# Splitting the branch projection of a hybrid decoder layer by token batch, with its second half behind the first output product

## The edit

- ya is split by batch. For batch 0 it is one `grouped` product for each chunk, before the output product of batch 0. For batch 1 it takes the places that the output product of batch 1 had, behind the output product of batch 0; the ya tiles of the ring are given back only then. The gating, merging, copying and output product of batch 1 come later still: the gating is in the midst of `retrieve(0)`, the merging behind the query product of round 1 and the output product around the scores of round 1.
- The gla product is made by batch too (`gate_product`), so that `tha` has the layout of `grouped`. `mgt` is laid out by batch. VectorE copies batch 0, ScalarE batch 1.
- `merge_pool` does for each batch four matmuls that move 64 columns of the identity, where four with 128 columns served both batches. It stands ahead of the last chunk of ya; `merge_branch` moves 128 columns, twice for each batch.
- Four glb tiles go from fill 3 to fill 5: `GLB_FILL` = (0, 0, 0, 0, 2, C). With that the order of the stream changes.
- `multiplier(0)` and `(1)` and `recurrence(0)` and `(1)` move ahead, from behind `gates_of(1)` to before and between the convolutions of chunks 4 and 5. `recurrence(2)` goes ahead of `conv(7)`, and the gating of branch b ahead of `recurrence(7)`.
- `LATE_BUFS` = 3: gather 5 waits for `o_done` 2. `weighted(0)`'s row vectors are made after the second output product, as before, and ScalarE copies them after the exponential of round 0.

```diff
-LATE_BUFS = 2
+LATE_BUFS = 3
-GLB_FILL = (0, 0, 0, 4, 6, C)
+GLB_FILL = (0, 0, 0, 0, 2, C)
...
+            def gate_product(k):
+                pe.wait_ge(*ring_full(("gla", k)))
+                for b in range(2):
+                    last = grouped(GLA_BANK, own_rows(k)[:, b * BATCH:(b + 1) * BATCH], ring[:, ring_slot(("gla", k)), :],
+                                   k == 0 and b == 0, k == C - 1 and b == 1, b * GC)
+                last.then_inc(used, 1)
...
-            for c in range(C):
-                pe.wait_ge(ya_ready, c + 1)
-                own_product("ya", range(c, c + 1), YA_BANK, lambda k: yat[:, k, :], C)
+            def branch_product(b, ks):
+                for c in ks:
+                    if b == 0:
+                        pe.wait_ge(*ring_full(("ya", c)))
+                        pe.wait_ge(ya_ready, c + 1)
+                    last = grouped(YA_BANK[b], yat[:, c, b * BATCH:(b + 1) * BATCH], ring[:, ring_slot(("ya", c)), :],
+                                   c == 0, c == C - 1)
+                    if b == 1:
+                        last.then_inc(used, 1)
+                return last
+
+            def merge_pool(b):
+                out = ps[:, MGT_BANK[b], 0:C * BATCH].rearrange("p (h j t) -> p h j t", h=2, t=BATCH)
+                tokens = ident[:, :].rearrange("p (h t) -> p h t", h=2)[:, :, b * BATCH:(b + 1) * BATCH]
+                for j in range(HD // P):
+                    mm(out[:, :, j, :], thb[:, j * P:(j + 1) * P], tokens, start=j == 0, stop=False)
+
+            def merge_branch(b):
+                pe.wait_ge(mrg_ready, b + 1)
+                out = ps[:, MGT_BANK[b], 0:C * BATCH].rearrange("p (g j t) -> p g j t", j=2, t=BATCH)
+                for j in range(2):
+                    last = mm(out[:, :, j, :], tha[:, b * GC + j * P:b * GC + (j + 1) * P],
+                              ident[:, :].rearrange("p (g t) -> p g t", t=BATCH), start=False, stop=j == 1)
+                last.then_inc(mgt_done, 1)
+
+            branch_product(0, range(C - 1))
             pe.wait_ge(thb_ready, 1)
-            for j in range(HD // P):
-                mm(merged_out(j), thb[:, j * P:(j + 1) * P], ident[:, :], start=j % 2 == 0, stop=False)
...
+            for b in range(2):
+                merge_pool(b)
+            branch_product(0, range(C - 1, C)).then_inc(branch_done, 1)
+            merge_branch(0)
             pe.wait_ge(wo_in, 16 * C)
...
-            output_product(0, OUT_ORDER).then_inc(o_done, 1)
-            output_product(1, OUT_ORDER[0:1])
+            output_product(0, range(C)).then_inc(o_done, 1)
+            branch_product(1, range(1))
             pe.wait_ge(mask_ready, GROUPS)
             collected(0)
-            output_product(1, OUT_ORDER[1:4])
+            branch_product(1, range(1, 4))
             normal_transposes(0)
             query_product(0, 0)
-            output_product(1, OUT_ORDER[4:5])
+            branch_product(1, range(4, 5))
             query_transposes(0)
-            output_product(1, OUT_ORDER[5:6])
+            branch_product(1, range(5, 6))
             scores(0)
-            output_product(1, OUT_ORDER[6:8]).then_inc(o_done, 1)
+            branch_product(1, range(6, C))
+            query_product(0, 1)
+            merge_branch(1)
+            query_transposes(1)
+            output_product(1, range(2))
+            scores(1)
+            output_product(1, range(2, C)).then_inc(o_done, 1)
...
             norm_rows(0)
-            query_product(0, 1)
-            query_transposes(1)
-            scores(1)
...
+            for c in (0, 1):
+                multiplier(c)
             for c in (4, 5):
                 x_out(c, 0)
...
             for n in range(2):
+                if n:
+                    recurrence(0)
                 conv(2 * n + 2)
                 if n:
                     weight_low(3 * n + 4)
+                    recurrence(1)
                 conv(2 * n + 3)
...
-            recurrence(0)
-            recurrence(1)
             conv(6)
             weight_low(10)
+            recurrence(2)
...
+            def gated_branch(b):
+                dve.wait_ge(*(multiplied("ya") if b else (branch_done, 1)))
+                cols = slice(b * GC, (b + 1) * GC)
+                V.scalar_tensor_tensor(tha[:, cols], tha[:, cols], 1.0, ps[:, YA_BANK[b], 0:GC], ALU.add, ALU.mult)\
+                    .then_inc(mrg_ready, 1)
```

More of the change, by code:

```diff
@@ L272, in layer @@
     diag = place("diag", [P, DIAGS, BATCH], F32, r)
-    uv = [place(f"uv{s}", [P, 2 * D], F32, r) for s in range(BUFS - LATE_BUFS)]
+    assert r[0] <= at_x[0]
+    r, early = [at_x[0]], BUFS - LATE_BUFS
+    uv = {s: place(f"uv{s}", [P, 2 * D], F32, r) for s in (early, *range(early))}
     r = [region]
@@ L280, in layer @@
     final = place("final", [P, 2, GC], F32, r)
-    uv += [place(f"uv{s}", [P, 2 * D], F32, r) for s in range(BUFS - LATE_BUFS, BUFS)]
+    uv.update({s: place(f"uv{s}", [P, 2 * D], F32, r) for s in range(early + 1, BUFS)})
     assert r[0] <= region + 4 * C * D
@@ L469, in own_product, with grouped @@
                         .then_inc(used, 1)
+            def grouped(bank, stationary, moving, start, stop, at=0):
+                for g in range(GROUPS):
+                    last = mm(ps[g * BATCH:(g + 1) * BATCH, bank, at:at + GC], stationary, moving[:, g * GC:(g + 1) * GC],
+                              start=start, stop=stop)
+                return last
[5 more added lines that the diff above has]
+                last.then_inc(used, 1)
             def own_rows(k):
@@ L475, in logits_of @@
                 for kind, k in logits(fill):
-                    own_product(kind, range(k, k + 1), GLA_BANK if kind == "gla" else GLB_BANK, own_rows, C)
+                    if kind == "gla":
+                        gate_product(k)
+                    else:
+                        own_product(kind, range(k, k + 1), GLB_BANK, own_rows, C)
             def row_transposes(t):
@@ L628, in _ @@
+            branch_product(0, range(C - 1))
             pe.wait_ge(thb_ready, 1)
-            for j in range(HD // P):
-                mm(merged_out(j), thb[:, j * P:(j + 1) * P], ident[:, :], start=j % 2 == 0, stop=False)
             for b in range(2):
-                pe.wait_ge(mrg_ready, b + 1)
-                for j in (2 * b, 2 * b + 1):
-                    last = mm(merged_out(j), tha[:, j * P:(j + 1) * P], ident[:, :], start=False, stop=j % 2 == 1)
-                last.then_inc(mgt_done, 1)
@@ L637, in chunk_of @@
-            def chunk_of(t):
-                def rows(k):
-                    at = (k % 4) * P + (k // 4) * OWN
-                    return t[:, at:at + OWN]
-                return rows
-            pe.wait_ge(mgt_act, 1)
-            pe.wait_ge(wo_in, 16 * C)
-            merged_rows = chunk_of(mgt)
-            def grouped(bank, stationary, moving, start, stop):
-                for g in range(GROUPS):
-                    last = mm(ps[g * BATCH:(g + 1) * BATCH, bank, 0:GC], stationary, moving[:, g * GC:(g + 1) * GC],
-                              start=start, stop=stop)
-                return last
+                merge_pool(b)
@@ L655, in output_product @@
+            branch_product(0, range(C - 1, C)).then_inc(branch_done, 1)
+            merge_branch(0)
+            pe.wait_ge(wo_in, 16 * C)
             def output_product(b, ks):
                 for k in ks:
[L657 to L660 removed]
+                    if k == 0:
+                        pe.wait_ge((mgt_dve, mgt_act)[b], 1)
+                    last = grouped(O_BANK[b], mgt[:, b * GC + k * BATCH:b * GC + (k + 1) * BATCH], wo[:, k, :], False,
+                                   k == C - 1)
@@ L970, in _ @@
                 decay(c)
+            x_out(6, 0)
             mixed_out()
-            for c in range(4):
-                multiplier(c)
-            x_out(6, 0)
             x_out(6, 1)
             weight_high(10)
+            for c in (2, 3):
+                multiplier(c)
             ch.done(S_.activation(lam[:, 11, 1:2], lam[:, 11, 0:1], ACT.Tanh))
@@ L1277, in _ @@
             xc_low(7)
-            recurrence(2)
             recurrence(3)
@@ L1286, in _ @@
                 squared_multiplier(c)
-            for c in range(4, C):
+            for c in range(4, C - 1):
                 recurrence(c)
@@ L1422, in retrieve @@
                 decode(rd, 0, 3)
+                if rd == 0:
+                    gated_branch(1)
                 for p in range(2):
```

29 lines of the change are left out of this document (11 added, 18 removed).

## The kernel as it stood

| | us |
|---|---|
| median of 3 runs | 371.04 (370.98 to 373.2) |
| the profiled execution | 372.3 |
| its span on the slowest core (7) | 370.2 |
| spans of the other cores | 363.9 to 368.6 |

### Profiler output for the unedited kernel

The page is one execution under the profiler, slowest core; times in us unless marked ns, Lnnn a source line. Parts: engine busy times, 40 slices in busy tenths (PEclk is TensorE's granted clock), DMA queues, the critical chain, the costliest instruction groups (busy, mean ns, idle before and its releaser), DMA issues.

```text
span 370.2 us, 5360 instructions; the slowest of 8 cores (363.9 to 370.2 us)
## 1 busy us (share of the span) xinstructions
PE 244.3 (66%) x1999; PEld 148.8 (40%) x1999; DVE 244.9 (66%) x610; ACT 125.4 (34%) x269; POOL 85.4 (23%) x90
## 2 busy tenths in 40 slices
PE   4779999999999999956417564255352153233763
PEld 4447899896897446533102121022020010000332
DVE  2899979367579973386797444985467964444452
ACT  3739338548768912225211100311031210000001
POOL 0000000000031400171308333146323084342400
PEclk9999898899889899976558567569555555555596
DMA  7999999992969999089999999999999999999980
GB/s 184 325 339 318 335 322 335 326 324 90 281 229 300 317 333 348 14 274 318 331 335 330 343 344 338 340 342 330 329 339 335 339 325 348 336 340 339 337 285 18
DMA packets 22490, 111.21 MB, mean 300 GB/s; under 512 B 3088, under 2 KB 3504, under 8 KB 14400
## 3 DMA queue, kind: packets, MB, share of 16 engines
q0 software_dynamic: 10928, 72.37, 58.2%
q1 hardware_dynamic: 11152, 38.33, 31.8%
q10 hardware_dynamic: 384, 0.18, 0.2%
HBM read 110.61 MB, written 0.26 MB: 299 GB/s over the span
## 4 chain that ended last, share of the span: by engine, by line
DMA 39%; PE 36%; DVE 10%; issue 6%; POOL 4%; SPq 2%; ACT 1%; POOLq 0%; DVEq 0%; ACTq 0%
DMA uv<-uv_d,idx 31%; PE ps L461 8%; PE ps L454 6%; PE ps L456 6%; PE ps L455 6%; PE ps L651 5%; DMA ring<-wgr_d 5%; DMA uv<-uv_d,last_idx 4%; POOL uv L438 3%; PE ps L588 1%; SPq L377 1%; PE ps L667 1%; SPq L381 1%; DVE si L1408 1%; POOL uv L445 1%
## 5 line engine op out<-in xcount | busy, mean ns | idle before, releaser
L651 PE MATMUL ps<-uv,diag 128*32 128x256 f32 x512 | 61.7, 569 | 106.7 <-DVE diag L1466 104.4
L1459 DVE CUSTOM_DVE_ANT_0 junk<-h1dup,uv 128x1024 f32<-128x1024 f32 x64 | 78.5, 1226 | 64.2 <-DMA uv<-uv_d,idx 59.3
L438 POOL DMA_INDIRECT uv<-uv_d,idx x62 | 71.7, 1157 | 140.1 <-PE ps L651 104.5
L651 PEld LDWEIGHTS ps<-uv,diag 128*32 128x32 f32 x512 | 12.5, 132 | 149.9 <-DVE diag L1466 147.0
L1051 ACT ACTIVATE gz<-z 128x1 f32<-128x1 f32 x64 | 12.7, 203 | 130.8 <-DVE z L1459 130.5
L454 PE MATMUL ps<-ht_hi,whi 128*128 128x256 f32 (+1 forms) x128 | 38.4, 300 | 0.5 <-DVE ht_lo L1110 0.5
L456 PE MATMUL ps<-ht_hi,wlo 128*128 128x256 f32 (+1 forms) x128 | 37.8, 296 | 0.0
L455 PE MATMUL ps<-ht_lo,whi 128*128 128x256 f32 (+1 forms) x128 | 37.8, 295 | 0.0
L412 POOL DMA_DIRECT2D wo<-wo_d x8 | 4.4, 584 | 107.8 <-PE ps L456 107.8
L454 PEld LDWEIGHTS ps<-ht_hi,whi 128*128 128x128 f32 x128 | 26.0, 203 | 4.1 <-issue 2.7
L455 PEld LDWEIGHTS ps<-ht_lo,whi 128*128 128x128 f32 x128 | 26.0, 203 | 0.0
(11 more groups left out here) (194 smaller groups left out, 416.0 us busy)
## 6 DMA issues: line engine op xcount, KB each, us to landing
ring<-wgl_d SPq DMA_DIRECT2D x16, 512.0 KB, 18.6
ring<-wq_d SPq DMA_DIRECT2D x16, 512.0 KB, 13.6
ring<-wrnn_d SPq DMA_DIRECT2D x12, 512.0 KB, 18.1
ring<-wgr_d SPq DMA_DIRECT2D x8, 512.0 KB, 15.6
ring<-wpa_d SPq DMA_DIRECT2D x8, 512.0 KB, 7.0
wo<-wo_d POOLq DMA_DIRECT2D x8, 512.0 KB, 10.8
ring<-wxp_d SPq DMA_DIRECT2D x4, 512.0 KB, 15.2
ring<-wpb_d SPq DMA_DIRECT2D x4, 512.0 KB, 13.5
```

The lines of the kernel that those rows point to most:

```text
L438: G.indirect_dma_start(uv[j % BUFS][:, :], None, uv_d, bass.IndirectOffsetOnAxis(ap=idx[:, j:j + 1], axis=0))\
L651: last = mm(ps[g * BATCH:(g + 1) * BATCH, bank, 0:GC], stationary, moving[:, g * GC:(g + 1) * GC], start=start, stop=stop)
L1459: V.tensor_tensor_reduce(junk[:, :], h1dup[:, j // BATCH_SLOTS, :], uv[j % BUFS][:, 0:D], 1.0, 0.0, ALU.mult, ALU.add, z[:, j:j + 1]).then ...
```

## Expected

TensorE's chain to the first expert indices, then gathers of fixed length, bound the kernel. The output product 1.25 us earlier gave 372.3 - 1.25 = 371.05 for the profiled execution, 369.8 at the median; range 367.0 to 372.4.

## On the chip

Run time stayed within half a per cent, down by 0.48%.

Over 33 runs of each kernel the changed one takes 369.51 us at the median, the one before 371.59. The ratio is 0.9952, with a 95% interval of 0.9937 to 0.9968: 1.8 us less, and under the 1% that one measurement can tell from no change. The forecast was 369.8. Where in the following no ratio stands beside two medians, most executions of that kernel had one die over 1% longer than the other at a lower clock, and the comparison leaves such executions out.

The account below looks back on a forecast made before the run.

Parts of the forecast that it names:

- The pause, 0.9: In gates_of(1), TensorE stalls 0.9 us for a new ScalarE table load before gates_out(1); bounds 0 to 1.28.
- Alpha 1.05 later: The alpha-identity matmuls after yb come later by the table-load stall, 0.9, plus the moved glb products, 0.15.
- The reordered glb products: Four glb products moved from fill 3 to fill 5 cost TensorE +0.15 us; bounds -0.2 to +0.7.
- From alpha to the output product, 2.3 shorter: Batch 0's path: seven ya chunks 3.24, merge_pool 2.1, last chunk 0.46, gating, merging and copy 1.65 us.
- Output product 1.25 earlier: Batch 0's output product ends at 143.0 us, against 144.25 before.
- The time, -1.25: Whole kernel: the earlier output product carries through to the gathers and the end, 372.3 to 371.05 us.
- Slack behind gather 1, 9 us: Behind gather 1, delays cost nothing until about 9 us, since queued gathers last to about 184, gather 8 issuing at 174.43.
- q1's last tiles: Last four q1 ring tiles, waiting for batch 1's ya, land about 152 us, wanted at 153.5: free, narrowly.
- Rival 1, the clock: A 0.81 clock on ya and output product takes 1.2 to 1.7 us more: 371.0, no change; 0.2 with rival 4.
- Rival 3: Ring tiles come late, so round 0's query product waits for q0's last tile: 372.5 to 374 us; chance 0.12.
- rival 2: Bubbles do not come: merge_pool at half time, no table-load stall, 0.4 from the clock: 367.5 us; chance 0.18.
- Rival 4: Gathers' end is set by a shared memory rate, so an earlier start is given back; 0.2 together with rival 1.

Follow-up runs that it names:

- after_third: The changed kernel, unchanged, run again on the second chip as the measure for runs beside it: 369.2 us.
- table_again: The changed kernel with the Tanh table loaded early, ahead of gates_out(1), rerun on the second chip: 369.64 us.
- before_again: The kernel before the change, unchanged, on the third chip: 369.62 us in its one run.
- moves_alone: The kernel before plus only the new order of glb logits, multipliers and recurrences, ya not split, third chip: ratio to before 1.0103.
- after_again: The changed kernel, unchanged, on the third chip: median 370.11 us, ratio to before 1.0086.
- split_alone: The changed kernel with glb fills, multipliers and recurrences put back as before, split by batch kept, second chip: 368.0 us, ratio to before 1.0070.
- pool_late: The changed kernel with merge_pool(1) moved from ahead of the last ya chunk to just ahead of merge_branch(1), second chip: 371.38 us.
- dose_on: The changed kernel plus 24 idle transposes between merge_pool and batch 0's last ya chunk, second chip: 371.88 us, ratio to before 1.0188.
- table_early: The changed kernel plus a one-column Tanh behind multiplier(0) and (1), loading the table early, second chip: 369.15 us, ratio to before 1.0072.
- both: The changed kernel with table_early's added Tanh and pool_late's moved merge_pool(1) together, second chip: 371.91 us.
- dose_off: The changed kernel plus 24 idle transposes ahead of batch 1's output product, behind the scores, third chip: 372.77 us, ratio to before 1.0173.
- split_pool_late: split_alone with merge_pool(1) moved as in pool_late, second chip: 367.78 us, ratio to before 1.0086.

## Afterwards

### Why the prediction was right, and where not

- *The pause, 0.9*: the place and the releaser are right, and TensorE stands 0.93 us on the forecast's chip, 1.04 in after_third. But it costs the chain 1.29 us at full clock, as long as the load (44.78 to 46.07 from the start of `gates_of(1)` to alpha, table_again against after_third). The forecast's upper bound, 1.28, was the size. Where it is paid depends on where the load is put: taking it away gave 0.3 in all.
- *Alpha 1.05 later*: 1.27 at 1.00, counted from the start of `gates_of(1)` (44.80 to 46.07). The load is all of it. The reordered glb products, set at +0.15, cost nothing that shows.
- *From alpha to the output product, 2.3 shorter*: 10.63 to 8.46 at 1.00, 2.2 shorter. Right. `merge_pool` took 1.93 for 16 records at 1.00 and 2.29 at 0.81, forecast 2.1. The eight records with 128 columns of before_again took 1.00 at 1.00, 0.125 each, against 0.121 with 64: half the columns save next to nothing. The weight load sets the pace, as both the row on 6 columns and the Trainium skill ("TensorE: Matmul & The Clock Gate", section "LDWEIGHTS (loading the stationary operand)") had it; the 1.7 worked out from the page was too low by the trace.
- *Output product 1.25 earlier*: 0.89 at 1.00, counted from the start of `gates_of(1)` (0.53 without that). On the forecast's chip it ended 0.75 earlier in the mean of the cores, 1.37 counted so.
- *The time, -1.25*: -1.8 measured. The steps at equal clock give 0.9. On the forecast's chip, counted from the start of `gates_of(1)`, gather 0 comes 1.5 us earlier in the mean of the cores, and 0.76 on cores 6 and 7, which set the time there. Cores 0 to 3 of the kernel before were at 0.81 from 93 to 107 us and for some 15 us more between 126 and 146; in the changed one they had 1.00 in the first stretch, and the second lay 4 to 8 us earlier. There alpha comes 0.7 later, from the start of `gates_of(1)`, and not 1.27. This sizes the clock's part at 0.6 us at alpha, which with the 0.9 makes the 1.5; it is read from one execution each and was not tested on that chip.
- *Slack behind gather 1, 9 us*: this step failed. It came from the depth of the queue at gather 8. What runs dry is later, in the second round's gathers, at 195 us: they follow `hidden(0)`, and from some 17.6 us behind gather 0 on the end comes later. `hidden(0)` stood 13.1 to 14.3 us behind gather 0 before, so the slack was about 4 us and not 9. The forecast moved `o_done` 2 by 8 us and called it free. At 1.00 it is free within what single cores differ by, and so it was in the profiled execution (214.7 against 214.75); at 0.81 gather 0 to the end is 2 to 3 us longer (211.8 to 214.3 on cores 4 to 7 of moves_alone and after_again).
- *q1's last tiles, "free, narrowly"*: at 1.00 TensorE waits 0.64 us for one (row 150.19 of core 4 above). It was not free, but off the path to gather 0.
- *Rival 1, the clock*: called no change at worst. It is the stronger mechanism: it goes with a loss of 0.9% on the third chip and, by the medians, of 1.2% on the second, where the forecast's chip has a gain of 0.5%. Rival 3 (late tiles for round 0) and rival 2 did not come. Rival 4 (an earlier start is given back by a shared memory rate) does not show: of the cores with `hidden(0)` less than 17 us behind gather 0, the 25 whose gather 0 comes before 149 us take 212.95 us from there to the end, and the 21 from 152 us on 212.99.
- *Range*: 367.0 to 372.4 held the time on the forecast's chip. Against what it stood for, chip and clock, it was helped by two errors of opposite sign, a chain that gains 0.9 and not 1.25 and a clock better than assumed. That the sum came within 0.3 us of the median is in part luck.

Open: what in the moves brings the 0.81. TensorE's busy time does not tell it: 20.00 and 20.50 us in the stretches 80 to 100 and 100 to 121 on core 0 of before_again, 19.11 and 20.51 in after_third, 20.00 and 20.49 in split_alone, which has none. Open too: why the forecast's chip rewards the change, and ScalarE's stand in pool_late and moves_alone on cores 0 to 3.

### What to carry to other kernels

Work moved behind the start of a transfer stream is free only as long as the consumer that returns the buffers still keeps up one full round later; follow the queue to its second turn, and at the lower clock. A wait removed on one engine shows the next one: here the split and the moved recurrences each lose alone. Where a forecast is under 1%, compare steps between cores at the same granted clock, and the whole on more than one chip, before believing either the gain or the loss.

### What the hardware did that was not expected

- The 0.81 of 2.4 GHz comes in pairs of cores and not only by die. In before_again cores 4 and 5 have it from 123 us on and 6 and 7 do not; in dose_on cores 6 and 7 get it at 140 us, 0 to 3 at 124, 4 and 5 not at all. The Trainium skill ("TensorE: Matmul & The Clock Gate", section "🎯 Why this matters for your kernels") says to expect the 13/16 clock with three or more cores of a die busy. By it all eight cores would have had it in every kernel, as all do the same matmuls; these rows do not agree.
- It depends on the kernel: on the second and third chip 4 to 8 cores have it in 125 to 144 us in every kernel with the moves (4 in after_third, table_again, table_early, both and, with 6 from 140 us, dose_on, 6 in pool_late, 8 in after_again, moves_alone and dose_off), 2 in before_again, none in split_alone and split_pool_late. Where TensorE pauses behind the scores it gives way to 0.50. Where core 4 of after_third then comes back to 1.00, from 189 to 195 us, core 0 comes back to 0.81, from 198 to 204.
- It costs 3.4 us between alpha and the scores of one kernel in one execution (24.5 us against 21.0). At `hidden(0)` the same cores are 7.9 us apart and in span 6.35, but they are of different dies, and cores 0 to 3 have the unexplained wait behind the scores as well.
- A wait of 1.53 us was followed by the lower level, 0.50, for some 8 us on six cores (split_alone) and on seven (split_pool_late), and not on the others with the same wait.
